# An encoder layer on eight cores: halo rank, gMLP inputs and logits moved into the top-k search, projections accumulated by mixer, three more weight slots

**Trace summary.** How to read it: one execution, slowest core, us unless ns; L and a number is a source line. 1 busy time by engine, 2 the same in 40 slices (tenths; PEclk the granted TensorE clock), 3 DMA queues, 4 the chain that set the end, 5 groups by cost and what they waited for, 6 DMA issues and landing times.

```text
span 390.4 us, 5226 instructions; the slowest of 8 cores (378.7 to 390.4 us)
## 1 busy us (share of the span) xinstructions
PE 315.1 (81%) x1858; PEld 268.7 (69%) x1858; DVE 283.9 (73%) x451; ACT 238.2 (61%) x428; POOL 187.3 (48%) x117
## 2 busy tenths in 40 slices
PE   3447997888999694058399969878999999999992
PEld 1044654457997484027399959977999899999981
DVE  0678845899999999997927383266788776777774
ACT  2767886748986952016575674265776774656553
POOL 2045858898994394007986262905248022222200
PEclk9999998999999879559878857878888888888997
DMA  7999999773005999001842936957996999888501
GB/s 187 330 346 338 313 337 242 219 231 97 3 0 158 292 295 316 19 0 55 321 123 97 303 126 217 293 179 231 329 306 240 344 324 330 281 285 273 197 2 55
DMA packets 26860, 84.26 MB, mean 216 GB/s; under 512 B 3993, under 2 KB 6689, under 8 KB 26834
## 3 DMA queue, kind: packets, MB, share of 16 engines
q1 hardware_dynamic: 22400, 69.48, 55.3%
q10 hardware_dynamic: 4434, 14.45, 11.5%
HBM read 83.35 MB, written 0.56 MB: 215 GB/s over the span
## 4 chain that ended last, share of the span: by engine, by line
PE 43%; DVE 40%; ACT 7%; DMA 4%; issue 4%; SPq 1%; POOL 1%; DVEq 0%; ACTq 0%
DVE verdicts L1100 11%; PE ps L1781 8%; PE ps L1728 6%; PE ps L1694 4%; DMA h<-in_x 4%; PE ps L1439 4%; DVE down_lo L1340 2%; PE ps L1592 2%; PE ps L1751 2%; PE ps L1752 2%; PE ps L1753 2%; DVE search_row L1117 2%; DVE search_row L1116 2%; DVE y L1272 2%; DVE act_lo L1335 1%
## 5 line engine op out<-in xcount | busy, mean ns | idle before, releaser
L543 POOL TENSOR_TENSOR side<-side,cond 128x1024 f32<-128x1024 f32 x32 | 81.5, 2573 | 26.6 <-DMA side<-in_w 26.4
L715 ACT ACTIVATE side<-side 128x1024 f32<-128x1024 f32 x32 | 33.7, 1054 | 11.4 <-POOL side L543 7.7
L648 POOL TENSOR_TENSOR gate_lo<-ring,gate_hi 128x1024 fp32r<-128x1024 f32 x6 | 14.9, 2486 | 37.5 <-ACT gate_hi L926 37.5
L648 POOL TENSOR_TENSOR gate_lo<-more_slots,gate_hi 128x1024 fp32r<-128x1024 f32 x5 | 12.3, 2469 | 41.3 <-ACT gate_hi L926 41.3
L951 ACT ACTIVATE conv<-ps,conv_w 128x128 f32<-128x128 f32 x22 | 10.1, 461 | 31.2 <-DVE ps L1316 31.2
L1781 PE MATMUL ps<-h,ring 128*128 128x130 f32 x192 | 27.3, 305 | 0.0
L1781 PEld LDWEIGHTS ps<-h,ring 128*128 128x128 f32 x192 | 26.6, 219 | 0.3
L1728 PE MATMUL ps<-gate_hi,h_hi 128*128 128x256 f32 x88 | 26.7, 304 | 0.0
L1728 PE MATMUL ps<-gate_lo,h_hi 128*128 128x256 f32 x88 | 26.5, 302 | 0.0
L1728 PE MATMUL ps<-gate_hi,h_lo 128*128 128x256 f32 x88 | 26.5, 301 | 0.0
L1340 DVE TENSOR_TENSOR down_lo<-ring,down_hi 128x1024 fp32r<-128x1024 f32 x13 | 23.0, 1776 | 4.6 <-ACT down_hi L971 4.6
(11 more groups left out here) (349 smaller groups left out, 962.4 us busy)
## 6 DMA issues: line engine op xcount, KB each, us to landing
ring<-in_w SPq DMA_DIRECT2D x62, 512.0 KB, 7.5
more_slots<-in_w SPq DMA_DIRECT2D x28, 512.0 KB, 6.6
side<-in_w ACTq DMA_DIRECT2D x27, 512.0 KB, 5.1
h<-in_x SPq DMA_DIRECT2D x4, 1024.0 KB, 13.2
side<-in_w SPq DMA_DIRECT2D x7, 512.0 KB, 18.1
ring<-in_w SPq DMA_DIRECT2D x3, 1024.0 KB, 22.1
more_slots<-in_w SPq DMA_DIRECT2D x2, 1024.0 KB, 22.3
bias<-f_dram SPq DMA_DIRECT2D x1, 2048.0 KB, 13.5
```

The source lines that it names most:

```text
L543: pool.tensor_tensor(slot(unit), slot(unit), cond[:], ALU.mult).then_inc(ada_weighted, 1)
L648: pool.tensor_tensor(r(gate_lo[u][:, 1]), slot(("gate", 2 * p + 1)), gate_hi[u][:, 1], ALU.subtract).then_inc(gate_low_odd, 1)
L715: act.activation(t, t, ACT.Copy, accum_out=ada[:, c:c + 1]).then_inc(ada_rest_summed, 1)
```

**Old kernel.**

| | before |
|---|---|
| time, median of 2 runs | 396.25 us |
| the profiled execution's own time | 392.29 us |
| its span on the slowest core (core 7) | 390.4 us |
| spans of the 8 cores | 378.7 to 390.4 us |
| granted TensorE clock, core 7 | 0.858 |
| busy TensorE / VectorE / ScalarE / GpSimd | 315.1 / 283.9 / 238.2 / 187.3 us |
| moved by DMA | 84.26 MB, 216 GB/s on average |

**Reference program.**

```python
# SEQ 1024, D_MODEL 1024, 4 mixers of 256 channels, top-k 256 of 1024 keys, D_FF 2816
h = rms_norm(x, norm1_g) * (1.0 + sc1) + sh1          # shift, scale, gate from silu(c) @ w_ada + b_ada
z = h @ w_in
za, zq, zk, zv, zqi, zki, zwi, zc, zdq, zdk, zdv = split(z)
ya = u * (W_s LN(v) + b), [u, v] = gelu(za)           # A: gMLP over blocks of 128 positions
# B: sparse attention
score = sum_h wi * relu(qi_h . ki) ; score[inadmissible] = -inf
idx = top_k(score, 256)
yb = softmax(q . k[idx] / 8 + bias) @ v[idx]          # 4 heads of 64
yc = pooled(zc) @ pool_w * pool_scale                 # C: trailing means over 2, 4, 8, 16 minus identity
yd = softmax_with_sink(dq . dk / 8 + bias) @ dv       # D: window of 128, 4 heads, 2 key heads
y = rms(stack(ya, yb, yc, yd)) * mix_out_g            # each mixer's 256 channels normalised alone
x = x + g1 * (y @ w_out)
h = rms_norm(x, norm2_g) * (1.0 + sc2) + sh2
a, gate = split(h @ w_up)
x = x + g2 * ((gelu(causal_conv3(a)) * gate) @ w_down)
return rms_norm(x, final_g)
```

**Modification.**

1. Input units are reordered: the local attention's queries, keys and values come before the sparse attention's queries. The sparse logits are made two heads at a time in two pairs of PSUM banks that are used twice.
2. The halo rank closes within the search: ties are marked on GpSimd between the low halves of h, ScalarE's second sum starts at the block's own 64 keys, VectorE keeps one reduction between search steps, and the remaining arithmetic, to `chosen_ready`, is GpSimd's. The halo logits are read from PSUM by VectorE with the bias in one instruction, and the scaling by the softmax sum moves behind the value product.
3. The local softmax stands between search steps 7 and 6 and steps 1 and 0 of the low half. gMLP inputs 0 and 1 are ahead of the selection's end, inputs 2 and 3 between the turns of the heads.
4. Mixers are normalised as they become ready (C and D, then A, then B), and the projection accumulates tiles 4 to 7, then 0 and 1, then 2 and 3, two output tiles per bank.
5. Three more slots (`spare`) take part in the ring, with an explicit list of places.

```diff
+SPARES = 3
+LOADS_IN = ("k0", "k1", "v0", "v1", "dq0", "dq1", "q0", "dk", "dv", "q1", "c0", "c1", "a0", "a1", "a2", "a3")
+PLACES_IN = (R[4], R[5], R[0], R[1], X[0], X[1], X[2], R[2], R[3], R[5], R[0], R[1], R[4], X[0], X[1], R[2])
+PLACES_OUT = (R[3], X[2], R[5], R[0], R[1], R[4], X[0], X[1])
+PLACES_FFN = (*M, R[2], R[3], X[2], R[5], R[0], R[1], R[4], X[0], X[1])
...
-                    sp.wait_ge(dsa_turned, HEADS)
+                    sp.wait_ge(logits_biased, HEADS)
...
# GpSimd
+            for i in range(HB):
+                ins = pool.tensor_scalar(t_b[:, i], s2_b[:, i], own[:, i:i + 1], None, ALU.is_equal)
...
+            pool.tensor_tensor(t_b, t_b, before[:].unsqueeze(1).to_broadcast([P, HB, 64]), ALU.mult).then_inc(ties_counted, 1)
...
+            pool.wait_ge(keys_ranked, 2 * HB - 1)
+            plink(pool.tensor_tensor(beaten[:, 0:1], beaten[:, 0:1], beaten[:, 1:2], ALU.add))
+            plink(pool.tensor_tensor(beaten[:, 0], beaten[:, 0], beaten[:, 3], ALU.add))
+            plink(pool.tensor_scalar(chosen[:], beaten[:, 0], float(TOPK), 1.0, ALU.is_lt, ALU.subtract))
+            plink(pool.tensor_scalar(own[:], own[:], NEG / 2, -1.0, ALU.is_lt, ALU.mult))
+            plink(pool.tensor_tensor(chosen[:], chosen[:], own[:], ALU.add))
+            pool.tensor_tensor(t_b, chosen[:].unsqueeze(2).to_broadcast([P, HB, 64]), own_col[:]...,
+                               ALU.mult).then_inc(chosen_ready, 1)
...
-            pool.tensor_tensor(halo_logit[:], halo_logit[:], backwards(halo_bias[:]), ALU.add).then_inc(logits_biased, 1)
...
# VectorE
             search(high, 13, 0)
+            dve.wait_ge(ties_counted, 1)
+            dve.tensor_reduce(beaten[:, 3], t_b, AX, ALU.add).then_inc(ties_counted, 1)
...
-            search(low_half, 15, 0)
+            search(low_half, 15, 6)
+            ...  (local softmax, as before)
+            search(low_half, 5, 1)
+            ...  (its reciprocals, as before)
+            search(low_half, 0, 0)
...
-            vlink(dve.tensor_tensor(t_b, s2_b, own_i, ALU.is_gt))
-            vlink(dve.tensor_reduce(beaten[:, 2], t_b, AX, ALU.add))
-            vlink(dve.tensor_tensor(t_b, s2_b, own_i, ALU.is_equal))
-            vlink(dve.tensor_tensor(t_b, t_b, before[:].unsqueeze(1).to_broadcast([P, HB, 64]), ALU.mult))
-            vlink(dve.tensor_reduce(beaten[:, 3], t_b, AX, ALU.add))
...
-            dve.tensor_tensor(t_b, chosen[:].unsqueeze(2).to_broadcast([P, HB, 64]), own_j, ALU.mult).then_inc(chosen_ready, 1)
-            for hd in range(3):
-                mask(hd)
-            dve.wait_ge(logits_biased, HEADS + 1)
-            vlink(dve.scalar_tensor_tensor(out=halo_logit[:], in0=barred[:, 0:HK], scalar=NEG, in1=halo_logit[:], ...))
+            dve.wait_ge(logits_done, HEADS + 1)
+            vlink(dve.scalar_tensor_tensor(out=halo_logit[:]..., in0=ps[:, 6:8, 0:HK // 2], scalar=HD ** -0.5,
+                                           in1=backward_halves, op0=ALU.mult, op1=ALU.add))
             vlink(dve.tensor_reduce(smax[:, 3, 0:1], halo_logit[:], AX, ALU.max))
             dve.tensor_scalar(sneg[:, 3, 0:1], smax[:, 3, 0:1], -1.0, None, ALU.mult).then_inc(halo_max, 1)
-            mask(3)
+            for hd in range(HEADS):
+                mask(hd)
...
# TensorE
+            turn(0)
+            mixer_input(3)
+            turn(1)
+            values(0)
+            turn(2)
+            ...  (pool)
+            values(1)
+            turn(3)
+            values(2)
+            ...  (halo values)
+            values(3)
+            ...
+            features(slice(4, KD), 3, 4, 1)
+            ...  (gMLP's gate)
+            for g in range(N_OUT):
+                project(g, range(4, KD))
+            features(slice(0, 2), 3, 4, 3)
+            for g in range(N_OUT):
+                project(g, range(2))
+            features(slice(2, 4), 5, 4, 5)
+            for g in range(N_OUT):
+                project(g, range(2, 4)).then_inc(unit_done, 1)
```

More of the change, by code:

```diff
@@ L71, in ffn_loads @@
 def ffn_loads():
-    order = [("gate", 0), ("gate", 1), ("up", 0), ("up", 1), *(("out", j) for j in range(SLOTS, N_OUT)),
+    order = [("gate", 0), ("gate", 1), ("up", 0), ("up", 1),
              ("gate", 2), ("gate", 3), ("down", 0)]
@@ L86 @@
 PE_AT = {u: i for i, u in enumerate(PE_UNITS)}
-RING = [("ada", c) for c in ADA_FIRST] + PE_UNITS[3:N_IN + SLOTS] + ffn_loads()
+LOADS_IN = ("k0", "k1", "v0", "v1", "dq0", "dq1", "q0", "dk", "dv", "q1", "c0", "c1", "a0", "a1", "a2", "a3")
+RING = [("ada", c) for c in ADA_FIRST] + [("in", n) for n in LOADS_IN] + [("out", j) for j in range(N_OUT)] + ffn_loads()
 SIDE = PE_UNITS[1:3] + [("ada", c) for c in ADA_REST]
@@ L101 @@
 SIDE_SLOTS = 5
[L104 to L107, removed]
+R, X, M = ([(kind, i) for i in range(n)] for kind, n in (("ring", SLOTS), ("spare", SPARES), ("more", MORE_SLOTS)))
+PLACES_IN = (R[4], R[5], R[0], R[1], X[0], X[1], X[2], R[2], R[3], R[5], R[0], R[1], R[4], X[0], X[1], R[2])
+PLACES_OUT = (R[3], X[2], R[5], R[0], R[1], R[4], X[0], X[1])
+PLACES_FFN = (*M, R[2], R[3], X[2], R[5], R[0], R[1], R[4], X[0], X[1])
+PLACE = {RING_FROM + n: place for n, place in enumerate(PLACES_IN + PLACES_OUT)}
+PLACE.update({n: PLACES_FFN[(n - FFN_AT) % len(PLACES_FFN)] for n in range(FFN_AT, len(RING))})
+PAIR_SIGNALS = (R[0], R[2], R[4], M[0], M[1], M[2], M[3], R[3])
+FIRST_SUMS = 4
 LATE = 3 * KD
-BASE = 16512
+BASE = 1152
 LIMIT = 229344
@@ L135, in build @@
         more_slots = at("more_slots", [P, MORE_SLOTS, D], place[0])
-        logit = new("logit", [P, HEADS, S])
+        bias = new("bias", [P, HEADS, S])
+        spare = new("spare", [P, SPARES, D])
         ring = new("ring", [P, SLOTS, D])
@@ L239, in build @@
         junk = new("junk", [P, 2, S], U8)
+        verdicts = new("verdicts", [P, S], BF16)
         ident = new("ident", [P, P])
@@ L311, in build @@
         ring_loaded = [sem(f"ring_loaded_{i}") for i in range(SLOTS)]
+        spare_loaded = [sem(f"spare_loaded_{i}") for i in range(SPARES)]
         (c_loaded, c_spread, cond_ready, cond_copied, tables_loaded, first_params_loaded, params_loaded, x_loc_loaded, consts_set, bias_row_made,
@@ L346, in early_pair, with place_of, place_loaded @@
             if p < 3:
[L347 to L354, removed]
+                where = ring[:, 2 * p:2 * p + 2]
+            elif p < 5:
+                where = more_slots[:, 2 * p - 6:2 * p - 4]
+            else:
+                where = (early_k, early_ki, early_v)[p - 5][:]
+            return where, place_loaded(*PAIR_SIGNALS[p])
+        def place_of(kind, i):
+            return {"ring": ring, "spare": spare, "more": more_slots}[kind][:, i]
+        def place_loaded(kind, i):
+            return {"ring": ring_loaded, "spare": spare_loaded, "more": more_loaded}[kind][i]
         def slot(unit):
@@ L372, in load_signal @@
                 return early_pair(n // 2)[1], 16
[L373 to L380, removed]
+            turns = sum(PLACE[m] == PLACE[n] for m in range(RING_FROM, n + 1)) + (PLACE[n] in PAIR_SIGNALS)
+            return place_loaded(*PLACE[n]), 16 * turns
         def unit_loaded(unit):
@@ L394, in unit_used @@
             kind, i = RING[n]
[L395 to L396 removed]
+            if kind == "in" and i in ("k1", "v0", "v1"):
+                return w_lo_ready, ("k1", "v0", "v1").index(i) + 1
             if kind == "down":
@@ L639, in _ @@
             pool.sem_inc(pool_ready, 1)
-            for j in range(MIDDLE, LATE):
+            for j in range(16, LATE):
                 ada_product(j)
@@ L798, in _ @@
                 rank(kk - 1, kk)
-            rank(KD - 1, KD + 2)
+            rank(KD - 1, KD + 1)
+            ada_sums(FIRST_SUMS, FIRST_SUMS + 2)
+            rank(KD + 1, KD + 2)
             copy_out("k1", k[:, 1], pair(4))
@@ L1184, in _ @@
-            vlink(dve.scalar_tensor_tensor(out=halo_logit[:], in0=barred[:, 0:HK], scalar=NEG, in1=halo_logit[:],
-                                           op0=ALU.mult, op1=ALU.add))
+            dve.wait_ge(logits_done, HEADS + 1)
+            limit = halo_bias[:]
+            backward_halves = bass.AP(tensor=limit.tensor, offset=limit.offset + HK - 1, ap=[limit.ap[0], [-(HK // 2), 2], [-1, HK // 2]])
+            vlink(dve.scalar_tensor_tensor(out=halo_logit[:].rearrange(halves, b=2), in0=ps[:, 6:8, 0:HK // 2], scalar=HD ** -0.5,
+                                           in1=backward_halves, op0=ALU.mult, op1=ALU.add))
@@ L1568, in _ @@
             mm.then_inc(swa_logits_done, 1)
-            pe.wait_ge(dq_halo_ready, HEADS)
+            pe.wait_ge(halo_rows_ready, HEADS)
             for t in range(2):
-                mm = pe.matmul(bank(4, 0, P), dq_halo[:, t], dk[:, 0:P], start=(t == 0), stop=(t == 1))
+                mm = pe.matmul(bank(5, 0, P), dq_halo[:, t], dk[:, 0:P], start=(t == 0), stop=(t == 1))
             mm.then_inc(swa_logits_done, 1)
-            pe.wait_ge(logits_out, HEADS)
+            for i in range(2):
+                loaded(f"q{i}")
```

(114 more changed lines are left out.)

469 lines of the change are left out of this document (226 added, 243 removed).

**Effect.** Faster: a run takes 3.4% less time than it did.

The changed kernel takes 386.16 us (median of 11 runs, 379.87 to 388.50) where the kernel before took 396.23 us in the same session (10 runs). The ratio is 0.966, with a 95% interval of 0.955 to 0.978: faster, by 3.4% and not by the 6% forecast. Each ratio in this document compares only executions that were not slowed by a lower clock on some of the cores, so it is not the quotient of the two medians (386.16 / 396.23 is 0.975). A later measurement beside the kernel before gave 0.970 (0.967 to 0.974).

A forecast was written before the change was run, and what follows sets the result against it. The prediction took a chain through VectorE, with TensorE waiting, as the bound: -21.8 us up to the halo transposes, then +3.6, -5.6 and -4, together about -28; with 4 held back, 372 us, range 363 to 384.

The forecast's parts named there:

- VectorE's chain bounds the stage: From the selection to the halo transposes, TensorE waits for a chain through VectorE; it is busy 18.0 of 32 us there.
- The search grows by 5.2 us: In the search, the local softmax and one tie reduction come back into VectorE's work and add 5.2 us.
- The selection keeps its 10 us: Behind the search, the selection was to end near 168 us, where it had ended at 162.8.
- not 21.8: At the halo transposes: their start was to move from 195.25 to near 173.5 us, 21.8 us less.
- From the transposes to the feed-forward part 6 us less: Behind the transposes: a gMLP input +3.6 us, local transposes and values leaving -5.6, norms of y -4.
- the 4 counted: At the norms of y, for which TensorE waits: projections of ready mixers cover them in part, -4 us.
- The 4 us held back: Reserve of 4 us kept from the gain of about 28, for risks on TensorE, GpSimd and the clock.
- a full TensorE: Before 151 us TensorE is nearly full; gMLP inputs (7.3), halo logits (7.5) and local work must fit some 22 us.
- a longer GpSimd queue: GpSimd also gets the ties and might deliver chosen keys and biased logits late; with a low clock, about 394 us.
- a lower clock: In the feed-forward part, a busy TensorE may get a clock near 0.71 instead of 0.83, adding about 20 us.
- Loads do not bind: After 151 us loads should not limit: the DMA engines' share is 0.32 to 0.72, with three more slots.

**Why the prediction was right in direction and too large in size.**

The prediction said 372 us, 24 us less. The ratio of 0.966 on 396.23 us makes about 383 us, a gain of 13; on single cores the traces show 7 us at 0.93 (core 5, 381.7 to 375.0) and 9 us where the clock was 0.858 before and 0.832 after (core 7, 390.4 to 381.1). The gain came from taking the halo rank and the halo logits out of VectorE's chain, and on core 5 about half of it (11.6 us in the selection and 4.2 in two small scalings, of 29.1) was lost again where VectorE and GpSimd now work at the same time.

- **That VectorE's chain bounds the stage, and that taking the halo rank and the halo logits out of it brings the gain: right.** Between the selection's end and the halo transposes 32.8 us became 3.7. With the rank's end and the halo logits put back behind the selection, three heads' masks ahead of the halo logits as before, and everything else left as changed, the transposes start 9.5 us later and the time from the search's end to the first feed-forward matmul grows by 8 to 10 us, of the 12 to 13 us that the change had taken from it. This is the main cause of the faster time.
- **The search grows by 5.2 us: right on the chip of the result, not everywhere.** It was 5.4 on core 5, and 3.9 to 7.9 on the eight cores. But GpSimd now marks ties in the order in which it also multiplies streamed weights. On another chip, in the changed kernel with ScalarE's features moved ahead, it waited 8.5 to 12.5 us for such a load on four cores and VectorE 3.5 to 7.5 us for the ties; the search ended at 163 to 165 us, where a variant of the kernel before ended it at 149 to 152. That kernel's ratio to the kernel before was 1.004 (0.997 to 1.011), so by the traces the longer search took back there what the later part had gained. Whether the unaltered change would be faster on that chip was not measured.
- **The selection keeps its 10 us ("the selection should end near 168"): this is the step that failed.** The prediction moved the selection as a block, 162.8 plus 5.2, at durations from a stretch in which GpSimd was idle, because it waited for the halo logits. The change removes that wait, GpSimd runs its last bias additions and five wide products through the selection, and VectorE's instructions with two SBUF inputs go from 1.28 to 3.2 us each: 21.8 us instead of 10.2. So the transposes came 12.2 us earlier and not 21.8. With the five products left out and GpSimd held idle in that stretch, the selection took 12.7 to 13.8 us and the kernel 377.38 us, beside 386.15 us in the same session for the changed kernel with ScalarE's features moved ahead, which has nearly the unaltered one's time from the search's end to the feed-forward part (88.7 us against 86.7 and 88.2). In the kernel before, five GpSimd multiplications added there lengthened the selection from 9.7 to 13.7 us to 15.9 to 19.5.
- **From the transposes to the feed-forward part 6 us less: wrong, it was 5.3 us more** (57.5 became 62.8). TensorE's queue of heads and gMLP inputs took 2.8 us longer. From the values' end to the projections' end it took 3.8 us less, near the 4 counted. But 6.3 us came back behind them: all eight residual updates now run after the last projection (2.2 us, where one of 0.35 was left before), behind a small addition that takes 2.3 us beside GpSimd's work, as it did before, and two small scalings of 8 columns take 2.27 us each instead of 0.17, with GpSimd's products beside them; no run took those products away.
- **The 4 us held back** were meant for a full TensorE, a longer GpSimd queue and a lower clock. TensorE was not the limit in the selection, where it stood idle for 7.8 of 21.8 us. The clock part is real only where the chip grants less: at 0.82 to 0.83 the feed-forward part took 135 us, at 0.88 and more 129. Whether the change itself lowers the clock is not shown; the two lowest cores of the kernel before had 0.858 and 0.862 and took 131.5 and 132.0 us. GpSimd was the right engine to worry about. Its longer queue cost time on the second chip (the wait for the ties); what cost most on the first is that it worked at the same moment as VectorE.
- **Loads do not bind: right for the ring**, as in the changed kernel no wait of TensorE for a load reached 0.7 us behind 100 us, on any core; **for the side weights it failed**, as GpSimd's waits of 8.5 to 12.5 us for the conditioning weights on the second chip show.

The Trainium skill has the mechanism in "SBUF — State Buffer", section "Who interferes with whom": VectorE's second SBUF read port is the only one GpSimd has, a VectorE instruction with two SBUF inputs contends with a GpSimd instruction that reads SBUF, and the form of `tensor_scalar` that also writes its accumulator stays out of it. By its section "SBUF: two separate sides" whichever starts first keeps the port for its whole instruction. The trace agrees: 1.28 us became 3.2 us with two inputs, somewhat less than one product (2.37) waited for and the instruction's own time, 3.65 together, and the counting instruction kept its 1.28 us. By the same section TensorE and ScalarE never wait for others there; the run without the five products agrees, with unstretched instructions beside a fully busy TensorE.

**What to carry to other kernels.**

A duration read beside an idle neighbour holds only as long as the neighbour stays idle. Before a wait is taken away, look at which engine was parked on it and what it will do instead, and price VectorE's two-input instructions with GpSimd's next wide instruction added (1.28 and 2.37 us here, and it took 3.2). And moving an instruction ahead in one engine's order does not shorten a chain when the work that it passed now stands ahead of the chain's next link on the same engine: with ScalarE's features moved ahead of its sums the projections ended 7 us earlier, and the first feed-forward matmul came no sooner.

**What the runs showed of the hardware that was not expected.**

- What a VectorE instruction loses beside GpSimd's wide products hardly depends on its own size: 8 columns took 2.27 us instead of 0.17, 256 columns in two instructions 4.0 to 4.9 us instead of 0.76, 1024 columns 3.2 us instead of 1.28, and the scan of 1024 columns 4.3 instead of 2.3.
- GpSimd pays as well: 3.28 us for a product that takes 2.37 alone.
- The granted clock differed between chips, executions and cores of the same program. In its two profiled executions the changed kernel had 0.826 to 0.942 on one chip and 0.815 to 0.831 on another, where single cores of other executions had up to 0.943. With it went the feed-forward part: 135 us against 129.
- How late a side load lands differed as well: the wait for the same conditioning weight was 3.3 us on core 5 of the result and up to 12.5 us on the second chip.
